# Memory caches of the sample requests: cast on the way into SBUF, without a DRAM copy in bf16

## The edit

The DRAM buffers `b_kt` and `b_v` go, and with them the eight cache pieces in the list of `to_bf16`. The pieces of FFN weights behind them in the list take their places. In the sample group the same eight loads are issued at the same points, now with the float32 caches as the source, so that the DMA casts as it writes SBUF. The wait for the last cache piece goes.

```diff
-    b_kt = dint("b_kt", [128, 64, 256])
-    b_v = dint("b_v", [128, 32, 512])
...
             late = [("mix", c) for c in range(0, O_FGU, 4096)]
-            caches = [("cache", 2 * n + e) for n in range(4) for e in range(2)]
             ffn = [("ffn", c) for c in range(O_FGU, O_FD, 4096)]
-            pieces = late + caches + ffn
+            pieces = late + ffn
...
                     nm, k = pieces.pop(0)
-                    if nm == "cache":
-                        dst, src = (b_v[:, 8 * (k // 2):8 * (k // 2) + 8, :], cvL[:, 8 * (k // 2):8 * (k // 2) + 8, :]) if k % 2 else (
-                            b_kt[:, 16 * (k // 2):16 * (k // 2) + 16, :], ckT[:, 16 * (k // 2):16 * (k // 2) + 16, :])
-                    else:
-                        c1 = k + 4096
-                        dst, src = b_late[:, k:c1], w_late[:, k:c1]
+                    dst, src = b_late[:, k:k + 4096], w_late[:, k:k + 4096]
                     pool.dma_start(out=dst, in_=src).then_inc(*bf_done[nm].up(k))
...
                     def keys_in(q_):
-                        pool.dma_start(out=KTs[q_ % 2], in_=b_kt[:, 16 * q_:16 * q_ + 16, :]).then_inc(*kt_in[q_ % 2].up(q_))
+                        pool.dma_start(out=KTs[q_ % 2], in_=ckT[:, 16 * q_:16 * q_ + 16, :]).then_inc(*kt_in[q_ % 2].up(q_))
 
                     def values_in(q_):
-                        pool.dma_start(out=Vs[q_ % 2], in_=b_v[:, 8 * q_:8 * q_ + 8, :]).then_inc(*vs_in[q_ % 2].up(q_))
+                        pool.dma_start(out=Vs[q_ % 2], in_=cvL[:, 8 * q_:8 * q_ + 8, :]).then_inc(*vs_in[q_ % 2].up(q_))
 
                     pool.wait_ge(*conv_done.at("s", 1))
                     pool.wait_ge(*br_out[0].at(3))
-                    pool.wait_ge(*bf_done["cache"].at(7))
```

More of the change, by code:

```diff
@@ L338, in build_program @@
         w1_in = {nm: counter("w1_" + nm, 16) for nm in W1}
-        bf_done = {nm: counter("bf_" + nm, 16) for nm in ("mix", "cache", "ffn")}
+        bf_done = {nm: counter("bf_" + nm, 16) for nm in ("mix", "ffn")}
         x_in = [counter("x_in%d" % i, 16) for i in range(4)]
```

## The computation

```python
qm = mq.reshape(B, L, MEM_HEADS, MEM_HEAD_DIM)            # 4 heads of 128
s = jnp.einsum('blhd,bmhd->bhlm', qm, mem_k).astype(jnp.float32) * (MEM_HEAD_DIM ** -0.5)
p = jax.nn.softmax(s, axis=-1).astype(mem_v.dtype)
om = jnp.einsum('bhlm,bmhd->blhd', p, mem_v).reshape(B, L, D_MEM)
p_mem = jnp.einsum('ble,ed->bld', om, w_mem_out)
# sample: mem_k = cache_mem_k[l], mem_v = cache_mem_v[l], each (128, 256, 4, 128) float32
```

## Baseline

| | before |
|---|---|
| time, median of 3 | 1415.8 us |
| profiled execution | 1414.48 us |
| its span (slowest core; cores 1386.8 to 1412.9) | 1412.9 us |
| PE busy | 1256.1 us (89%) |
| DVE, ACT, POOL busy | 47%, 36%, 18% |
| GpSimd's DMA queue (q0) | 55.06 MB, 25.2% of 16 engines' span |
| SyncE's and other DMA queues (q1) | 113.61 MB, 24.0% |
| casts `ckT` to `b_kt`, 4 of 1024 KB (median to landing) | 28.0 us |
| casts `cvL` to `b_v`, 4 of 1024 KB | 18.8 us |
| loads of `b_kt` into SBUF, 4 of 1024 KB | 17.9 us |
| loads of `b_v` into SBUF, 4 of 1024 KB | 14.6 us |

### Its profile

How to read it: one execution, slowest core, us unless ns; L and a number is a source line. 1 busy time by engine, 2 the same in 40 slices (tenths; PEclk the granted TensorE clock), 3 DMA queues, 4 the chain that set the end, 5 groups by cost and what they waited for, 6 DMA issues and landing times.

```text
span 1412.9 us, 23498 instructions; the slowest of 8 cores (1386.8 to 1412.9 us)
## 1 busy us (share of the span) xinstructions
PE 1256.1 (89%) x8228; PEld 630.5 (45%) x8228; DVE 665.8 (47%) x1017; ACT 514.1 (36%) x1091; POOL 255.7 (18%) x378
## 2 busy tenths in 40 slices
PE   5977987987987646999999998899999999999997
PEld 2434444444444434444444445444444444444455
DVE  4936877867956454445545554521222221121132
ACT  4437568567456562223333333321111111111111
POOL 4623434425224131001111011110000000000000
PEclk9999999999999755999999999999999999999998
DMA  9986947947810599707575322798110120030030
GB/s 179 141 170 110 161 96 120 162 106 102 168 54 33 151 329 323 288 8 180 118 190 109 105 64 77 246 269 206 60 60 1 70 79 1 16 127 9 0 104 24
DMA packets 46370, 170.15 MB, mean 120 GB/s; under 512 B 12125, under 2 KB 13149, under 8 KB 36897
## 3 DMA queue, kind: packets, MB, share of 16 engines
q0 software_dynamic: 12240, 55.06, 25.2%
q1 hardware_dynamic: 34017, 113.61, 24.0%
HBM read 176.05 MB, written 71.43 MB: 175 GB/s over the span
## 4 chain that ended last, share of the span: by engine, by line
PE 68%; DVE 9%; DMA 8%; issue 6%; ACT 5%; POOL 3%; DVEq 0%; SPq 0%; ACTq 0%; POOLq 0%
PE Q L480 52%; PE Q L911 11%; DMA arena<-wkv 4%; PE Q L637 2%; DMA arena<-b_kt 1%; DVE arena L1411 1%; DMA h_d<-arena 1%; DMA o_nhs<-arena 1%; POOL arena L1729 1%; ACT arena L1130 1%; ACT arena L938 1%; DVE arena L1405 1%; DMA x_d<-arena 1%; POOL stat L1704 1%; DVE stat L1518 1%
## 5 line engine op out<-in xcount | busy, mean ns | idle before, releaser
L480 PE MATMUL Q<-arena 128*128 128x512 bf16 (+3 forms) x5096 | 940.7, 346 | 85.3 <-DMA arena<-b_kt 10.6
L480 PEld LDWEIGHTS Q<-arena 128*128 128x128 bf16 x5096 | 459.8, 101 | 564.1 <-issue 126.2
L1691 DVE TENSOR_TENSOR arena<-arena,Q 128x512 bf16<-128x512 f32 (+1 forms) x110 | 66.7, 607 | 264.1 <-PE Q L480 256.7
L1702 POOL TENSOR_SCALAR stat<-stat 128x1 f32<-128x1 f32 x70 | 18.1, 259 | 833.8 <-ACT arena L938 833.0
L911 PE MATMUL Q<-arena 128*128 128x512 bf16 x748 | 162.3, 379 | 0.0
L1312 ACT ACTIVATE arena<-Q 128x512 f32<-128x512 f32 (+1 forms) x110 | 58.6, 534 | 281.3 <-PE Q L480 277.9
L1270 ACT ACTIVATE arena<-Q 128x512 f32<-128x512 f32 (+1 forms) x120 | 63.3, 534 | 167.2 <-PE Q L480 161.5
L911 PEld LDWEIGHTS Q<-arena 128*128 128x128 bf16 x748 | 73.2, 98 | 87.9
L1644 DVE SCALAR_TENSOR_TENSOR arena<-arena,Q 128x512 f32<-128x512 f32 (+1 forms) x120 | 71.0, 605 | 84.9 <-PE Q L480 67.6
L938 ACT ACTIVATE arena<-Q 128x1024 bf16<-128x1024 f32 x34 | 34.8, 1024 | 162.6 <-PE Q L911 119.2
L1673 DVE SCALAR_TENSOR_TENSOR arena<-Q,stat,gA 128x1024 f32<-128x1024 f32 x17 | 21.8, 1283 | 111.4 <-POOL stat L1704 111.4
(11 more groups left out here) (181 smaller groups left out, 1092.6 us busy)
## 6 DMA issues: line engine op xcount, KB each, us to landing
b_late<-w_late POOLq DMA_DIRECT2D x22, 1024.0 KB, 13.8
arena<-x_all SPq DMA_DIRECT2D x34, 512.0 KB, 5.2
arena<-b_late SPq DMA_DIRECT2D x10, 1024.0 KB, 15.1
arena<-b_late SPq DMA_DIRECT2D x8, 1152.0 KB, 18.6
x_d<-arena SPq DMA_DIRECT2D x17, 512.0 KB, 8.6
arena<-x_d SPq DMA_DIRECT2D x17, 512.0 KB, 3.3
y<-arena SPq DMA_DIRECT2D x17, 512.0 KB, 2.6
br_d<-arena SPq DMA_DIRECT2D x12, 512.0 KB, 15.5
```

Of the source, the lines that this page charges most:

```text
L480: ins = pe.matmul(out, lhsT=a, rhs=b, start=(start and i == 0), stop=(stop and i == n - 1))
L1691: dve.tensor_tensor(act3(j)[:, 0:G.W], sg3(j % 2)[:, 0:G.W], bank(2 * (j % 2) + 1)[:, 0:G.W], op=ALU.mult).then_inc(*act_ready.up(G.name, j))
```

## On the chip

Slower: a run takes 1.1% more time than it did.

| | before | after |
|---|---|---|
| time, median of 4 each | 1412.76 us | 1426.99 us |
| ratio to before, 95% interval | | 1.0110 (1.0079 to 1.0141) |
| slowest core's span in the profile | 1412.9 us | 1423.4 us |
| GpSimd's DMA queue over the run | 55.06 MB, 25.2% | 46.67 MB, 22.6% |

The change costs 1.1%, about 15 us (14.2 us between the two medians). Some executions of a kernel run slower on one die at a lower granted clock; times and ratios in this document leave these out.

The account below looks back on a forecast made before the run. The DMA engines were taken to bound the sample stage. The 1415.8 us before plus 20 us of extra DMA time for the casting loads, with nothing counted for loop two, gave about 1436 us; range 1419 to 1456 us.

Parts of the forecast that it names:

- Main cause: Sample stage, about 489 to 558 us: the cast moves into DMA engines with no time free, adding 20 us, nearly all seen.
- The path: Sample stage: first keys, third keys and last values come one behind the other, each with TensorE waiting or nearly so.
- By turn in the queue or by price: Rival, sample stage: loads land by turn beside SyncE's queue, casts as early as copies; 1412 us, no chance of its own given.
- Price of the cast: Sample stage: 5.4 us for one MB against 3.0 for copies; the 2.4 us difference over 8.4 MB makes 20 us.
- Loop one: Loop one: FFN pieces move up into the freed places, so it carries as many casts as before; no gain counted.
- Loop two counted for nothing: Loop two is relieved of the last casts, but TensorE is busy 100 of 100 us, DMA at 0.44; nothing counted.

## Review

### Why the prediction was nearly right, and what it missed

The forecast was a slowdown of 20 us, to 1436 us; the change took 1426.99 us against 1412.76, 1.0110 times as long (1.0079 to 1.0141). The direction and the cause held. One step failed, one link of the path was another than forecast, and the price of the cast was set too low. Of the 9 us by which the time was off, 3 lie in the start of the sum: it began at 1415.8 us, the median of three runs, and a fourth made that 1412.76.

- **Main cause, held.** The forecast said that the cast moves into the sample stage, where the DMA engines have no time free. The casting loads took 51.5 us of all sixteen engines for 8.39 MB, the copies before 26.4 us. TensorE's waits for keys and values rose from 7.4 to 34.2 us, and the stage, from the first key load to the first gate of loop two, from 69.2 to 90.3 us (medians of 8 cores). With the casting loads put into the old kernel and nothing else changed, the stage took 89.2 us and the kernel 1.4% longer; with loads of the same size and no cast, 69.8 us.
- **The path, one link other than forecast.** The forecast had the first keys, the third keys and the last values come one behind the other. On all eight cores after the change the chain is a store of recurrent states, the third keys, the last values. The store is in SyncE's queue, and GpSimd's program waits for it before it issues the second values and, behind them, the third keys.
- **By turn in the queue or by price: the rival fell.** The strongest way to the other side was that the loads land by their turn beside SyncE's queue, so that casts land as early as copies. They landed later, and so did the stores of the other queue: on the chains of the slowest cores the state store took 22.2 us instead of 13.9, the third keys 22.6 instead of 17.7. But it is the sum of the traffic that sets this. With 9.7 MB of loop two's loads issued behind the attention, the same cast of the third keys took 17.9 us, and the waits halved to 17.9 us, while the price of the cast stayed at 6.1 us for one MB. The kernel gained nothing by it (1.0127 times the time before), since TensorE then waited 14.5 us for loop two's inputs.
- **Price of the cast, mis-sized.** The forecast took 5.4 us for one MB from the down weights; the cache loads took 6.1, so the extra DMA time was 25 us, not 20. The stage grew by 21.1 us; where the other 4 us went is not shown. That the estimate of 20 us and the growth agree is partly luck.
- **Loop one, held.** The forecast counted nothing there, as it would carry as many casts as before; it carries 22 where it had 23. With only 15 in it nothing became faster (the sample stage began at 480.7 us against 476.9). Two kernels with casting loads, one with the eight cache casts still in loop one and one without them, both took 1.0140 times the time before.
- **Loop two counted for nothing: the step that failed.** The forecast read one window, 600 to 700 us, in which TensorE was busy for 100 of 100 us, and took all of loop two for that. In the next 50 us TensorE was busy for 47.7 of 50 on the same core, and on core 7 for 45.6, where two stores beside the last FFN casts took 10.7 and 7.4 us and ScalarE waited for them. The stores of the first residual landed in 8.6 us in the median before and in 2.6 us after. Without those casts loop two took 354.8 us instead of 359.4, and with the FFN casts put back into it 360.8 us, the kernel then 1.4% slower than before. These 4.6 us are the largest part of what lies between the 21 us in the stage and the 15 us in the time. The other differences are an earlier start of the stage (1.6 us) and a shorter stretch behind loop two (2.1 us), and no run ties them to the change.

What stays open is whether the cast costs by the bytes that it reads, which are twice as many, or by the conversion: a cast packet took 1.95 times as long as a copied one, and no run separates the two.

### What to carry to other kernels

A cast by DMA has a price in DMA engine time, so put it where no engine waits for what it delays. Here the cast through DRAM writes and reads every tile once more and is still faster: the eight casts in loop one cost nothing that could be seen in the time (1.0140 with them and without, beside casting loads), while in the sample stage the casting loads raised TensorE's waits from 7.4 to 34.2 us. Before writing off traffic in a stretch where TensorE looks full, read every window of that loop, not one, and look for stores on which an engine waits ahead of the work that TensorE needs.

### What the runs showed of the hardware that was not expected

- A load of float32 into bf16 took 6.1 us of sixteen engines for one MB written, 1.95 times the copy's 3.1; the casts from DRAM to DRAM took 7.1 (47.4 us for 6.64 MB).
- The casts of one queue also delayed the stores of the other queue: a 512 KB store on the chain went from 13.9 to 22.2 us, with the DMA share at about 1.00 in both kernels. A full DMA share does not tell the rate: it stood beside 313 to 339 GB/s before and beside 201 GB/s after.
